# A gMLP branch moved from ahead of the attention to behind it

## What was changed

Own x no longer comes transposed from DRAM: GpSimd casts its rows, TensorE transposes them, ScalarE and VectorE evict halves. Queries of the second pass' heads are projected behind the first chunk's keys and values. The second pass takes chunks 2 to 15 and then 0 and 1, so the own chunks lie in the two x buffers when the attention ends. The first 512 gate columns of the gMLP are projected as an extra "chunk" beside step 31; the rest of the gMLP runs behind the attention, ahead of the output projection, with its weights loaded and scaled during the second pass. `catT` no longer goes through DRAM. The output weights come in halves. The roots of heads 8 to 15 are taken on GpSimd.

```diff
+    def chunk(j):
+        return j if j < NCH else (j - NCH + 2) % NCH
+    def query_unit(n):
+        return n // 2 % 2, 2 * (n // 4) + n % 2
+    GATES = {5: 0, 6: 1, 7: 2, 8: 3, 10: 4, 11: 5, 13: 6, 14: 7}
...
@block.sync
-        e.dma_start(out=cat_scr, in_=catT).then_inc(cat_out, 16)
-                e.dma_start(out=catT, in_=cat_scr).then_inc(cat_in, 16)
+        e.wait_ge(head_done, 16)
+        e.dma_start(out=lnG[:], in_=row_bcast(lng_d)).then_inc(gmlp_in, 16)
+        e.dma_start(out=lnB[:], in_=row_bcast(lnb_d)).then_inc(gmlp_in, 16)
+        e.dma_start(out=bsb[:], in_=row_bcast(bs_d)).then_inc(gmlp_in, 16)
...
@block.gpsimd
+        for T in range(NT):
+            e.wait_ge(own_in[T], 16)
+            if T >= 3:
+                e.wait_ge(own_tr, 2 * (T - 2))
+            e.tensor_copy(xbf[T % 3], xown[T]).then_inc(own_bf, 1)
...
-        e.wait_ge(pj_mm, 24)
+        e.wait_ge(tab_ready, 4)
+        e.wait_ge(pos_read, 6)
         e.dma_start(out=wv, in_=wv_d[0]).then_inc(wv_in[0], 16)
...
+            if j == 16:
+                e.wait_ge(x_ssq, NTA)
+                e.dma_start(out=gm[2], in_=wgm_d[2]).then_inc(gm_in[2], 16)
...
+        e.wait_ge(kv_mm, 8 * LAST + 4)
+        e.dma_start(out=gm[3], in_=wgm_d[3]).then_inc(gm_in[3], 16)
+        e.wait_ge(kv_mm, 8 * NW)
+        e.dma_start(out=gm[0], in_=wgm_d[0]).then_inc(gm_in[0], 16)
...
+        e.wait_ge(head_done, 16)
+        e.dma_start(out=gm[1], in_=wgm_d[1]).then_inc(gm_in[1], 16)
...
@block.tensor
+        for c in range(2):
+            for T in range(4 * c, 4 * c + 4):
+                turn_own(T)
+            queries(2 * c)
+            r_broadcast(c)
+            queries(2 * c + 1)
...
         for u in range(8):
             kv_part(0, u, 0)
             kv_part(0, u, 1)
-        e.wait_ge(u_mul, 16)
+        for n in range(4, 8):
+            queries(n)
...
-            elif j < LAST:
+            else:
                 kv_part(j + 1, b, 0)
+        kv_part(NW, 7, 1)
         values(8 * NW - 1)
...
+        e.wait_ge(exp_done, 32 * NW)
+        e.wait_ge(gm_scaled[3], 1)
+        e.wait_ge(ws_in, 16)
+        for t in range(NT):
+            if t >= 4:
+                e.wait_ge(gv_gelu, t + 5)
+            for k in range(KC):
+                ins = e.matmul(ps[:, t % 4, :], xT[t // 4][:, k, (t % 4) * 128:(t % 4 + 1) * 128], gm[3][:, k, :],
+                               start=k == 0, stop=k == KC - 1)
+            ins.then_inc(pj_mm, 1)
+            if t in GATES:
+                gate_matmul(GATES[t])
+        for i, (fc, tc) in enumerate(U_TILES):
...
+            if 8 + i in GATES:
+                gate_matmul(GATES[8 + i])
+            if i == 7:
+                for t in range(NT):
+                    turn_heads(t)
...
@block.vector
+        for t in range(NT):
+            ln_stats(t)
+            if t == 0:
+                e.wait_ge(gmlp_in, 48)
+            if t >= 1:
+                ln_affine(t - 1)
+            if t >= 3:
+                gate_bias(t - 3)
...
```

More of the change, by code:

```diff
@@ new lines, in build_nc @@
+    rdiag = at("rdiag", 200.75, [128, 4, 128], F32)
+    onesf = at("onesf", 202.75, [128, 128], F32)
+    identf = at("identf", 203.25, [128, 128], F32)
+    posi = [at("posi%d" % i, 20 + 2 * i, [128, CW], I32) for i in range(6)]
+    ang = at("ang", 32, [128, CW], F32)
+    kk = at("kk", 34, [128, CW], F32)
+    tabst = [at("tabst%d" % i, 108.5 + 4 * i, [128, 2, CW], F32) for i in range(2)]
+    wq = [at("wqa", 140.75, [128, 2, KC, 256], BF16), at("wqb", 68, [128, 2, KC, 256], BF16)]
+    gm = [at("gm%d" % i, kb, [128, KC, 512], BF16) for i, kb in enumerate((20, 68, 156.75, 4))]
@@ new lines, in build_nc @@
+    wob = [[at("wo%d%d" % (n, h), wo_at[n][h], [128, 8, 512], BF16) for h in range(2)] for n in range(4)]
+    catH = [at("catHa", 132.75, [128, 4, TOK], BF16), at("catHb", 196.75, [128, 4, TOK], BF16)]
+    h2T = [at("h2Ta", 36, [128, 8, TOK], BF16), at("h2Tb", 52, [128, 8, TOK], BF16)]
+    mx = [at("mxa", 84, [128, D], F32), at("mxb", 92, [128, D], F32)]
+    hb = [at("hba", 172.75, [128, D], BF16), at("hbb", 176.75, [128, D], BF16)]
+    xres = at("xres", 68, [128, D], F32)
+    g2b = at("g2b", 76, [128, D], F32)
@@ L160, in build_nc @@
[L160 to L163, removed]
+    actT = [at("acta", 164.75, [128, 4, TOK], BF16), at("actb", 116.5, [128, 4, TOK], BF16)]
+    wdb = [[at("wda0", 132.75, [128, 2, D], BF16), at("wda1", 196.75, [128, 2, D], BF16)],
+           [at("wdb0", 124.5, [128, 2, D], BF16), at("wdb1", 172.75, [128, 2, D], BF16)]]
@@ L164, in build_nc @@
+    sgt = [at("sgta", 188.75, [128, 512], F32), at("sgtb", 190.75, [128, 512], F32)]
+    g4b = at("g4b", 180.75, [128, D], F32)
+    gsq_f = at("gsq_f", 192.75, [128, D], BF16)
+    acc = [at("acc%d" % i, kb, [128, D], F32) for i, kb in enumerate((4, 12, 20, 28, 68, 76, 84, 92))]
     ps = es.enter_context(nc.psum_tensor("ps", [128, 8, 512], F32))
@@ L183, in build_nc @@
     tab_ready = sem("tab_ready")
-    tab_out = [sem("tab_out%d" % i) for i in range(3)]
+    tab_out = [sem("tab_out%d" % i) for i in range(2)]
     own_tab = sem("own_tab")
@@ L199, in build_nc @@
     rb_in = sem("rb_in")
-    x0_in = [sem("x0_in%d" % i) for i in range(4)]
+    own_in = [sem("own_in%d" % i) for i in range(8)]
+    own_bf = sem("own_bf")
+    own_tr = sem("own_tr")
+    own_evA = sem("own_evA")
+    own_evV = sem("own_evV")
     xT_in = [sem("xT_in0"), sem("xT_in1")]
@@ L471, in _ @@
[L471 to L488, removed]
+        e.dma_start(out=wq[0][:, 0, :, :], in_=wq_d[0]).then_inc(wq_in[0], 16)
@@ new lines, in _ @@
+        for T in range(NT):
[3 more added lines that the diff above has]
+            e.tensor_copy(xbf[T % 3], xown[T]).then_inc(own_bf, 1)
+            if T == 0:
+                e.dma_start(out=wq[0][:, 1, :, :], in_=wq_d[1]).then_inc(wq_in[1], 16)
+            if T == 3:
+                for g in range(2):
+                    e.dma_start(out=wk[:, g, :, :], in_=wk_d[g]).then_inc(wk_in[g], 16)
+            if T == 5:
+                e.wait_ge(x_ssq, 2)
+                e.wait_ge(own_bf, 2)
+                for g in range(2):
+                    e.dma_start(out=wq[1][:, g, :, :], in_=wq_d[2 + g]).then_inc(wq_in[2 + g], 16)
@@ L548, in _ @@
             if f >= 10:
-                count += 1
+                count += 2
                 pool_done[f - 2] = count
                 head_finish(f - 2)
+        e.wait_ge(head_done, 16)
+        e.dma_start(out=gm[1], in_=wgm_d[1]).then_inc(gm_in[1], 16)
+        e.wait_ge(av_mm, 8 * NW)
+        load_out(0, 1)
+        for t in range(NT):
+            e.wait_ge(ln_var, t + 1)
+            e.tensor_tensor(smc(490 + t), smc(480 + t), neghalf[:, 0:1], ALU.pow).then_inc(ln_rs, 1)
+            if t == 4:
+                e.wait_ge(pj_mm, 8)
+                for h in range(2):
+                    load_out(1, h)
+        e.wait_ge(c_tr, NT)
+        for h in range(2):
+            load_out(2, h)
+        e.wait_ge(pj_mm, 16)
+        for h in range(2):
+            load_out(3, h)
         def load_piece(p):
@@ L563, in _ @@
         e.wait_ge(d_mm, 32)
-        load_piece(2)
-        load_piece(3)
-        e.wait_ge(d_tr, 2 * NT)
-        load_piece(4)
+        for p in range(2, NGU):
+            load_piece(p)
         for p in range(NGU, 4 * NG):
@@ L593, in transpose_half, with turn_own @@
             return ins
+        def turn_own(T):
+            e.wait_ge(own_bf, T + 1)
+            if T >= 2:
+                e.wait_ge(own_evA, T - 1)
+                e.wait_ge(own_evV, T - 1)
+            if T == 4:
+                e.wait_ge(rb_copied, 1)
+            transpose_half(xbf[T % 3], 0, 4 + 2 * (T % 2)).then_inc(own_tr, 1)
+            transpose_half(xbf[T % 3], 1, 5 + 2 * (T % 2)).then_inc(own_tr, 1)
         def r_broadcast(c):
             e.wait_ge(r_diag, c + 1)
-            e.matmul(ps[:, 6 + c, :], onesf, rdiag.rearrange("p t q -> p (t q)"), start=True, stop=True).then_inc(rb_mm, 1)
@@ L659, in _ @@
[L659 to L671 removed]
+        e.wait_ge(ident_in, 16)
@@ L674, in kv_part @@
+        e.wait_ge(halfpi_set, 3)
+        for c in range(2):
+            for T in range(4 * c, 4 * c + 4):
[3 more added lines that the diff above has]
+            queries(2 * c + 1)
         def kv_part(j, u, half):
@@ L676, in kv_part @@
             X, bank = xT[j % 2], kv_bank(j, u)
+            if j == NW:
+                if half == 0:
+                    e.wait_ge(kv_read, n)
+                    e.wait_ge(gm_scaled[2], 1)
+                for k in range(11 * half, 16 if half else 11):
+                    ins = e.matmul(ps[:, bank, :], xT[u // 4][:, k, (u % 4) * 128:(u % 4 + 1) * 128], gm[2][:, k, :],
+                                   start=k == 0, stop=k == KC - 1)
+                if half == 1:
+                    ins.then_inc(kv_mm, 1)
+                return
             if half == 0:
                 if j == 0:
-                    if u < 4:
-                        e.wait_ge(gate_read, NT)
```

(210 more changed lines are left out.)

510 lines of the change are left out of this document (168 added, 342 removed).

## The program it belongs to

```python
h = _rmsnorm(x, pre_mix_g)
q, k, v, gu, gv = jnp.split(h @ w_in, splits, axis=-1)      # 1024 columns each
q, k = _apply_rope(q, cos, sin), _apply_rope(k, cos, sin)
attn_out = _diff_attention(q, k, v, lam, lambda_init, subln_g)   # 8 heads, 2 softmax maps each
# gMLP: u, v = gelu halves; v layer-normalised, mixed in chunks of 128 positions
v = _layernorm(gelu(gv), ln_g, ln_b).reshape(B, n, 128, 8, 128)
y = jnp.einsum('gpq,bnqgc->bnpgc', w_s, v) + b_s
gmlp_out = gelu(gu) * y
mix = jnp.concatenate([attn_out, gmlp_out], axis=-1) @ w_out
x = x + _rmsnorm(mix, post_mix_g)
f = (silu(h2 @ w_gate) * (h2 @ w_up)) @ w_down               # h2 = _rmsnorm(x, pre_ffn_g)
x = x + _rmsnorm(f, post_ffn_g)
```

## Baseline

| what | us |
|---|---|
| median of 3 runs | 3159.3 |
| profiled execution, its time | 3164.64 |
| profiled execution, its span (slowest core) | 3163.1 |
| TensorE busy | 2929.9 (93%) |
| VectorE busy | 1455.4 (46%) |
| ScalarE busy | 1260.5 (40%) |
| GpSimd busy | 122.6 (4%) |
| TensorE busy in 0 to 100 / 100 to 200 us | 49.96 / 25.26 |
| DMA in 0 to 100 us | share 0.94, 191 GB/s |
| TensorE busy in 1994 to 2048 us (one step, 54 us) | 52.37 |

### One profiled run, no edit

The page is one execution under the profiler, slowest core; times in us unless marked ns, Lnnn a source line. Parts: engine busy times, 40 slices in busy tenths (PEclk is TensorE's granted clock), DMA queues, the critical chain, the costliest instruction groups (busy, mean ns, idle before and its releaser), DMA issues.

```text
span 3163.1 us, 52431 instructions; the slowest of 8 cores (3143.7 to 3163.1 us)
## 1 busy us (share of the span) xinstructions
PE 2929.9 (93%) x20100; PEld 1469.9 (46%) x20100; DVE 1455.4 (46%) x2234; ACT 1260.5 (40%) x1522; POOL 122.6 (4%) x214
## 2 busy tenths in 40 slices
PE   3366899999999998999999999989999999999996
PEld 1123355555555454555555555544444444444442
DVE  4425256565655548644444444477233333333327
ACT  1145455555655555555555555544100000000002
POOL 0000000000000000000000000030000000000000
PEclk9678899999999999999999999999999999999998
DMA  9662367677757745232323232454754444444425
GB/s 196 133 108 62 92 126 170 121 166 126 175 118 154 110 91 124 52 70 62 72 66 67 67 68 55 86 122 160 135 92 80 80 80 80 78 71 73 72 64 190
DMA packets 85585, 325.33 MB, mean 103 GB/s; under 512 B 24544, under 2 KB 43232, under 8 KB 57568
## 3 DMA queue, kind: packets, MB, share of 16 engines
q0 software_dynamic: 24912, 220.47, 38.0%
q1 hardware_dynamic: 58704, 88.93, 10.2%
q10 hardware_dynamic: 1728, 12.58, 1.2%
HBM read 447.98 MB, written 21.00 MB: 148 GB/s over the span
## 4 chain that ended last, share of the span: by engine, by line
PE 85%; DVE 5%; DMA 4%; issue 2%; ACT 2%; SPq 1%; POOL 0%; another core or an unknown queue 0%; DVEq 0%; ACTq 0%; POOLq 0%
PE ps L696 14%; PE ps L693 14%; PE ps L727 14%; PE ps L804 10%; PE ps L812 10%; PE ps L827 10%; PE ps L712 8%; PE ps L776 3%; PE ps L667 2%; PE ps L654 1%; DMA wq<-w_q 1%; DMA r_scr<-r 1%; DMA xtokb<-x_all 1%; DMA qT<-ksta 1%; DVE oacc L1312 0%
## 5 line engine op out<-in xcount | busy, mean ns | idle before, releaser
L997 ACT ACTIVATE Ea<-ps 128x1024 bf16<-128x1024 f32 x512 | 496.3, 1022 | 370.4 <-PE ps L713 367.8
L997 ACT ACTIVATE Eb<-ps 128x1024 bf16<-128x1024 f32 x512 | 496.2, 1022 | 346.2 <-PE ps L713 346.2
L1283 DVE TENSOR_TENSOR oacc<-ps,oacc 128x774 f32<-128x774 f32 x240 | 230.7, 961 | 139.7 <-PE ps L727 131.8
L696 PE MATMUL ps<-wv,xTb 128*128 128x512 bf16 x1024 | 246.3, 383 | 8.6 <-issue 8.4
L693 PE MATMUL ps<-xTb,wk 128*128 128x512 bf16 x1024 | 246.9, 385 | 5.3 <-DVE rt L1257 3.4
L696 PE MATMUL ps<-wv,xTa 128*128 128x512 bf16 x1024 | 241.9, 380 | 5.9 <-DVE Vpa L1268 4.2
L693 PE MATMUL ps<-xTa,wk 128*128 128x512 bf16 x1024 | 242.0, 380 | 0.0
L1040 ACT ACTIVATE sgta<-ps 128x512 f32<-128x512 f32 x44 | 26.3, 597 | 518.0 <-PE ps L804 517.9
L1445 DVE TENSOR_TENSOR acc<-ps,acc 128x512 f32<-128x512 f32 x288 | 196.8, 690 | 52.2 <-DVE acc L1445 32.1
L827 PE MATMUL ps<-wda,acta 128*128 128x512 bf16 x768 | 173.6, 382 | 0.0
L804 PE MATMUL ps<-h2Ta,gub 128*128 128x512 bf16 x704 | 166.3, 379 | 2.4 <-ACT h2Ta L1033 1.2
(11 more groups left out here) (253 smaller groups left out, 3630.3 us busy)
## 6 DMA issues: line engine op xcount, KB each, us to landing
gub<-w_gate_up POOLq DMA_DIRECT2D x44, 1024.0 KB, 10.7
xTb<-xT POOLq DMA_DIRECT2D x16, 2048.0 KB, 22.4
xTa<-xT POOLq DMA_DIRECT2D x15, 2048.0 KB, 16.4
xtoka<-x_all POOLq DMA_DIRECT2D x26, 1024.0 KB, 7.7
xtokb<-x_all POOLq DMA_DIRECT2D x26, 1024.0 KB, 7.5
wda<-w_down POOLq DMA_DIRECT2D x12, 1024.0 KB, 17.8
wdb<-w_down POOLq DMA_DIRECT2D x10, 1024.0 KB, 18.8
wo<-w_out POOLq DMA_DIRECT2D x4, 2048.0 KB, 17.0
```

The lines of the kernel that those rows point to most:

```text
L696: ins = e.matmul(ps[:, bank, :], X[:, k, (u - 4) * 128:(u - 3) * 128], wv[:, k, :], start=k == 0, stop=k == KC - 1)
L997: e.activation(Eb[s // 2 % 2][:, 2 * (s % 2) + i, :], ps[:, 2 * i:2 * i + 2, :].rearrange("p a b -> p (a b)"), AF.Exp, scale=0.125).then_i ...
L1283: e.tensor_tensor(o2, p2, o2, ALU.add)
```

## A guess before measuring

The prediction took the new front to be bound by loads, not TensorE; 172 us gained there less 114 us lost behind the attention gave 58 us gained: 3102 us, between 3060 and 3155.

## On the chip

The kernel now needs 0.65% less time.

The changed kernel takes 3140.32 us (median of 18 runs) beside 3162.95 us of the kernel before in the same 18 rounds. The ratio is 0.9935 with a 95% interval of 0.9925 to 0.9945: faster by 0.65%, some 21 us. In the profiles of two experiments further down, the cores of one die ran at a lower granted clock, and most timed runs of the first four experiments were disturbed likewise; so stages are compared there core by core, spans only for undisturbed cores (a granted clock of 0.965 or more on the whole die), and a ratio is given for the last two experiments alone.

What follows compares the result with a forecast made beforehand.

Steps and rivals of the forecast that it cites:

- 172 won in the front: Start to first scores: gMLP work leaves, so first scores come at 215 us instead of about 385, 172 us gained.
- 114 lost behind the attention: Start of last chunk to end of output projection: 282 us instead of 168, 114 more.
- the 68 us: Front, behind the value weights' load: scaling, four value units, four query units, rotary work and shuffle, about 68 us.
- 118 us: Between attention and output projection: 384 matmuls for 83 us, gates and turned heads 10, norm standstill 25.
- the front's mechanism: New front is bound by loads, about 28 MB, not by TensorE, whose remaining work is about 93 us.
- 147 us of loads: Front: about 28 MB of weights and rows at 191 GB/s take 147 us.
- first scores at 215 us: End of the front: 147 us of loads, then about 68 us of work, give first scores at 215 us.
- the other side: Front: VectorE's chain of six angle batches, eight ropes and evictions holds first scores until 290 us; slower, chance 0.05.
- 25 us of TensorE standstill on the norm: Behind the attention: layer norm starts only when three constant rows load behind the last head; 25 us TensorE stall.
- the output projection at 110.5 us: Output projection behind the gMLP: put at 110.5 us in the 257 us sum for the back.
- 15 us of free TensorE time: Last chunk: its 52 us hold only 37.1 us of TensorE work; with gate columns beside it, a full 54 us chunk.
- The rival: VectorE's front chain holds first scores until 290 us and the norm chain stalls TensorE 80 us: 3230 us; slower, chance 0.05.

Runs made afterwards that it cites:

- two experiments further down: Changed kernel with norm gain and bias rows loaded in step 31, mean span 3125.7 us; the same plus normaliser stores out of the front, 3121.7 us.
- the first four experiments: Changed kernel with normaliser stores out of the front, 3136.7 us; norm rows in last step, 3125.7; both, 3121.7; first gate columns back behind the attention, 3136.8.
- the last two experiments: Changed kernel with stores moved and first attention loads held until last queries land, ratio 0.9866; the same plus norm rows in last step, 0.9818.

## Looking back

### Why the prediction was wrong

The forecast was a gain of 58 us: 172 won in the front, where the gMLP's TensorE work leaves and loads were to set the pace, less 114 lost behind the attention. Measured were 21 (24.8 in the mean of the cores of the two profiles). The direction and the kind of the exchange were right. Two terms failed, by 16 and 14 us: the 68 us put between the landing of the last weights and the first scores took 84, and the stretch between the attention and the output projection, put at 118 us (83 of matmuls, 10 of gates and turned heads, 25 of standstill), took 131.8, with 37.6 of standstill on the slowest core. Besides, the front's mechanism was wrong although its number came out.

**Main cause of the small gain: the gMLP was moved, not removed, and most of the shorter front is the moved work itself.** From the last values to the output projection the changed kernel takes 131.8 us in the mean of the cores, 17.1 before; the front became 154.4 us shorter. On the slowest cores 117 us of the front's 144 are TensorE work that left it (222.5 to 105.3 us busy). Only idle time can be won by a move, and over the whole span TensorE's fell by 14 us, from 233.2 to 219.2: 27 less in the front, 11 less in the steps before the last, 11 less in the last step, and 34 more between it and the output projection. The remaining 7 us are less busy time.

**The front: 172 forecast, 154 measured in the mean (144 on the slowest cores).** The sum "147 us of loads, then 68 us of work" gave first scores at 215 us; they came at 231.2 in the mean and at 241.5 on the slowest core.

The 147 us were right by luck. The last load, the value weights, landed at 146.8 us in the mean, but not because 28 MB had to pass at 191 GB/s: it was issued only at 129.5 us in the mean, since its memory held the positions and angles of the rotary tables until then, and on the slowest core the DMA engines were 9% busy in the 31 us ahead of it. (The sum also divides float32 bytes in DRAM by a rate that counts bytes as written: the profile has 1024 KB for a query load that is 2 MB of float32.) So VectorE's and ScalarE's table work set the time of the last load, which the forecast had named for the other side only.

The step that failed in the time is the 68 us behind the load: 84.4 in the mean, 92.4 on the slowest core. There four value and four query units ended at 206.2 us, and behind the last query matmul TensorE waited 35.4 us for the turned queries. Two waits that the forecast had at nothing stand in this. SyncE waited 44.5 us for two small stores while keys and queries stood behind them; with these stores moved out alone, first scores came at 224.9 us, where two kernels with the stores in the front had 232.6 and 232.9 on the same chip. And the last turned queries took 21 to 25 us to land, because 6 MB of loads had been issued just ahead of them; with these loads held back as well, they landed in 1.85 us and first scores came at 209.8 us. So the 215 us were attainable. What the sooner start is worth in the time stays open: that kernel ran on another chip, on which the kernel before took some 17 us longer, and about 8 of its 21 us went into steps that the same edit lengthened. In the changed kernel's own profile nothing is given back: first scores come at 220.5 us on one core and at 241.5 on another, and their spans are 3115.7 and 3141.7 us.

The Trainium skill, in "DMA: Bandwidth & Descriptors", section "Issuing engines are not separate DMA queues", says that DMAs started by different engines run on the same 16 DMA engines and interleave. The trace agrees: a 32 KB transfer issued by SyncE landed in 1.85 us alone and in 21 to 25 us behind GpSimd's loads.

**The back: 114 forecast, 130 measured in the mean (123 on the slowest cores).** The forecast's 25 us of TensorE standstill on the norm was the right suspect and too small: 133.5 us of stretch on the slowest core hold 95.9 of work, so 37.6 us stood, 24.1 of them at the first gate. With the norm's gain and bias rows loaded during the last attention step and the third row out of that wait, the stretch took 115.5 us instead of 131.8, and 116.0 against 133.9 on another chip, where the mean span fell by 20 us. So the late rows are 16 to 18 of the 37.6 us, less than the 25 that the forecast put on rows and norm together; the rest comes in small pieces, which stay when the rows are early: 17.3 us on one core (115.7 of stretch, 98.4 of work), 3 to 5 us each at the first gate, at later gates, at the columns behind them and at the turned heads. The late rows wait for the last head's memory; then the two that the first gate needs land within 9 us, and the third, counted on the same semaphore, 12.5 us later, while a 4 MB weight load runs. The second slip was to put the output projection at 110.5 us, the time of its matmuls alone: with the transposes of the norm's tiles in it, it takes 117.3 us; in the kernel before, its first 32 matmuls (8.75 us) ran ahead of it, while the heads finished.

**The gate columns beside the last step, counted as filling 15 us of free TensorE time, won nothing.** With them put back behind the attention, last step and stretch together took 192.3 us instead of 193.2: there they fill the standstill before the first gate. This was shown with the rows late; what the columns would win with the rows early was not tried.

**With the two waits of the front and the late rows gone together** the kernel was 58 us below the kernel before on its chip (40 to 76 by the interval): the forecast's gain, by a kernel that the forecast did not describe.

**Ways to the other side.** The rival (first scores at 290 us, 80 us of stall, 3230 us in all) named VectorE's chain in the front and the norm chain in the back. Both are there, and smaller: the angle batches hold the value weights back until 129.5 us, but first scores were never later than 241.7 us, and the stall was 37.6.

What stays open: why some steps of the first pass take 53 to 59 us on some cores and 52 on others. It differs between chips, also between kernels with the same front; no run here isolated it. And no run issued the value weights sooner.

### What to carry to other kernels

When work is moved from a stretch with idle time to one that is bound by the same engine, forecast the change by the engine's idle time on both sides, not by the length of the stretch that shrinks. For the place it moves to, list what each first instruction waits for, above all constants whose memory is freed late: here late rows cost 16 us in a kernel that gained 21, and the last of them was not even needed yet, but shared a semaphore with the others. Where a load lands at the forecast time, look at when it was issued before believing that its rate set it. And of a small transfer on the critical path ask which large loads are issued in the microseconds ahead of it.

### What the runs showed of the hardware

Two stores of 512 numbers each, 2 KB, took 29.7 and 14.8 us on the chain. The Trainium skill, in "DMA: Bandwidth & Descriptors", section "Rules for kernel authors", says that a last dimension that isn't contiguous becomes one descriptor per element; for these two stores that makes 1024 descriptors. The trace agrees in that 1280 of the 2220 packets between 139 and 185 us were under 512 bytes; no run here stored the numbers contiguously.

TensorE's granted clock was 1.00 in the 20.9 us before the standstill, 0.58 in the mean of it, so mostly the lower of its two levels, 1.2 GHz, and 0.94 in the 38.9 us behind. The first 16 matmuls behind it took 4.96 us on the timeline, later ones 3.62: the standstill costs a little more than its own length.
